# A four-half-layer decoder step on eight cores: eight landing slots and five high-part slots in place of nine and four, with one unit split earlier

## What was changed

The landing slots go from nine to eight, the slots of high parts from four to five. Unit 14, the first of the first MLP, is rounded and subtracted ahead of the first half of the new x; unit 15 stays between the halves. The second layer keeps its order.

```diff
-NSTG, NHI = 9, 4
+NSTG, NHI = 8, 5
@@ ScalarE
             split_hi(13)
             attn_hi(oT_hi[:, 6:8, :], ...)
+            split_hi(14)
 
             def to_mlp(l, rows):
                 b = U_MLP[l]
-                split_hi(b, b + 1)
+                if l == 1:
+                    split_hi(b)
+                split_hi(b + 1)
                 x_hi(f"mlp{l}", 0, rows)
                 split_hi(b + 2, b + 3)
                 x_hi(f"mlp{l}", 1, rows)
@@ VectorE
             split_lo(13)
             sum_heads("mk1", s[:, 0:512], 128, 8)
+            split_lo(14)
@@ VectorE, to_mlp
                 new_half(key, G_MLP[l], rows, 0, U_OUT[l] + 2, acc_bank((f"o{l}", 0)))
-                split_lo(b, b + 1)
+                if l == 1:
+                    split_lo(b)
+                split_lo(b + 1)
                 new_half(key, G_MLP[l], rows, 1, U_OUT[l] + 4, acc_bank((f"o{l}", 1)))
```

## What the kernel has to compute

```python
for i in range(DEPTH):                      # 2
    h = rms_norm(x, norm_mix[i])
    z = h @ (w_in_att if i == 0 else w_in_conv)
    o_self = window_attention(z) if i == 0 else gated_conv(z)
    o_x = cross_attend(rms_norm(qx), mem_k[i], mem_v[i])
    x = x + concat(o_self, o_x) @ w_out[i]
    hm = rms_norm(x, norm_mlp[i])
    x = x + square(relu(hm @ w_up[i])) @ w_down[i]      # 1024 -> 4096 -> 1024
```

## Baseline

| what | value |
|---|---|
| median of 3 runs | 346.48 us (345.37 to 358.17) |
| profiled execution | 346.37 us, its span 344.3 us |
| TensorE busy | 319.1 us, 93% |
| VectorE busy | 273.2 us, 79% |
| ScalarE busy | 255.8 us, 74% |
| loads from HBM | 100.32 MB, mean 294 GB/s |
| stretch 90 to 107 us | DMA share 0.77, 266 GB/s |
| stretch 107 to 187 us | DMA share 1.00, 333 GB/s |
| stretch 300 to 340 us | DMA share 0.66, 225 GB/s |
| load of a unit, issue to landing | 13.7 us median |
| waits of ScalarE's roundings for TensorE | 8.0 us in 8 waits, longest 2.7 us |

### Its profile

One profiled execution on the slowest core, in us unless ns is written; L12 is line 12 of the kernel. 1 busy time (PEld: TensorE's weight loads), 2 busy tenths in 40 slices (PEclk: granted clock), 3 DMA queues, 4 the chain that ended last, 5 costly groups with the idle time before them and its releaser, 6 DMA issues.

```text
span 344.3 us, 4053 instructions; the slowest of 8 cores (341.3 to 344.3 us)
## 1 busy us (share of the span) xinstructions
PE 319.1 (93%) x1526; PEld 196.4 (57%) x1526; DVE 273.2 (79%) x272; ACT 255.8 (74%) x304; POOL 29.0 (8%) x34
## 2 busy tenths in 40 slices
PE   1699898989998999999999999989899999999995
PEld 1476585446764666666666555555456566656662
DVE  2558997889668997797778879898888877987782
ACT  3397977696578897679778678998778977797760
POOL 0050003180103900000000000000000000000000
PEclk9999998999999999999999999999999999999999
DMA  6999999950389999999999999999999999999801
GB/s 128 315 341 341 303 365 326 343 185 0 124 300 301 329 313 323 326 339 345 342 338 354 343 343 342 327 324 329 356 336 337 320 347 344 330 348 345 292 5 32
DMA packets 15930, 101.39 MB, mean 294 GB/s; under 512 B 1798, under 2 KB 2822, under 8 KB 4136
## 3 DMA queue, kind: packets, MB, share of 16 engines
q1 hardware_dynamic: 15672, 100.60, 87.7%
q0 software_dynamic: 240, 0.54, 0.4%
HBM read 100.32 MB, written 0.82 MB: 294 GB/s over the span
## 4 chain that ended last, share of the span: by engine, by line
PE 61%; DVE 21%; DMA 7%; ACT 6%; SPq 3%; issue 1%; ACTq 0%; DVEq 0%
PE acc L344 11%; PE acc L346 10%; PE acc L345 10%; DVE w_lo L1004 10%; PE dn L344 8%; PE dn L345 8%; PE dn L346 8%; DMA w_stage<-wst 7%; ACT w_hi L695 3%; DVE w_lo L1009 2%; PE tp L603 1%; DVE x L1201 1%; SPq L282 1%; ACT p_s L766 1%; DVE xT_g L1018 1%
## 5 line engine op out<-in xcount | busy, mean ns | idle before, releaser
L1004 DVE TENSOR_TENSOR w_lo<-w_stage,w_hi 128x2048 fp32r<-128x2048 f32 x87 | 197.0, 2303 | 27.3 <-ACT w_hi L695 27.3
L695 ACT ACTIVATE w_hi<-w_stage 128x2048 fp32r<-128x2048 f32 (+1 forms) x91 | 165.8, 1851 | 15.9 <-PE acc L346 8.0
L344 PE MATMUL acc<-w_hi,xT_hi 128*70 128x512 f32 (+1 forms) x192 | 78.1, 407 | 6.1 <-DVE w_lo L1061 3.1
L346 PE MATMUL acc<-w_lo,xT_hi 128*70 128x512 f32 (+1 forms) x192 | 76.2, 397 | 0.0
L345 PE MATMUL acc<-w_hi,xT_lo 128*70 128x512 f32 (+1 forms) x192 | 76.2, 397 | 0.0
L344 PE MATMUL dn<-w_hi,uT_hi 128*70 128x512 f32 (+1 forms) x128 | 50.6, 395 | 0.0
L345 PE MATMUL dn<-w_hi,uT_lo 128*70 128x512 f32 (+1 forms) x128 | 50.3, 393 | 0.0
L346 PE MATMUL dn<-w_lo,uT_hi 128*70 128x512 f32 (+1 forms) x128 | 50.3, 393 | 0.0
L344 PEld LDWEIGHTS acc<-w_hi,xT_hi 128*70 128x70 f32 (+1 forms) x192 | 27.0, 141 | 25.8 <-issue 7.9
L346 PEld LDWEIGHTS acc<-w_lo,xT_hi 128*70 128x70 f32 (+1 forms) x192 | 27.0, 141 | 18.2 <-issue 0.8
L345 PEld LDWEIGHTS acc<-w_hi,xT_lo 128*70 128x70 f32 (+1 forms) x192 | 27.1, 141 | 14.9 <-issue 0.4
(11 more groups left out here) (148 smaller groups left out, 336.9 us busy)
## 6 DMA issues: line engine op xcount, KB each, us to landing
w_stage<-wst SPq DMA_DIRECT2D x91, 1024.0 KB, 13.7
w_stage<-wst SPq DMA_DIRECT2D x4, 256.0 KB, 8.0
memx<-mem SPq DMA_DIRECT2D x1, 1024.0 KB, 15.8
xhalo<-xh SPq DMA_DIRECT2D x1, 512.0 KB, 9.4
mkT<-xkT SPq DMA_DIRECT2D x2, 256.0 KB, 21.2
xvs<-xv SPq DMA_DIRECT2D x1, 512.0 KB, 16.5
con_b<-cb SPq DMA_DIRECT2D x1, 342.0 KB, 12.3
x<-xm SPq DMA_DIRECT2D x1, 280.0 KB
```

What stands on the lines that cost most here:

```text
L344: pe.matmul(out, a_hi, w_hi[:, sh, w], start=(first and j == 0), stop=False)
L346: mm = pe.matmul(out, a_hi, w_lo[:, sl, w], start=False, stop=(last and j == KU - 1))
L695: return act.activation(out, in_, ACT.Copy, **kw)
L1004: ins = dve.tensor_tensor(w_lo[:, n % NSTG, :], w_stage[:, n % NSTG, :], w_hi[:, n % NHI, :].bitcast(f32), ALU.subtract)
```

## A guess before measuring

TensorE was taken to set the MLPs' pace, with loads hardly slower (3.15 against 2.85 us a unit) and binding at the first MLP's end. 346.5 + 2.9 - 0.5 = 348.9 us; predicted 348.6, between 345.0 and 351.5 us.

## On the chip

Run time went up by 0.88%.

The changed kernel takes 350.02 us in the median against 347.17 us for the kernel before, run beside it; the ratio is 1.0088 with a 95% interval of 1.0068 to 1.0108, so about 3 us were lost (2.85 us between the medians, 3.06 us by the ratio). The medians are over eight runs each, two of them in a slower state of the chip; the ratio leaves those two out. The profiled execution took 348.44 us, its span is 346.5 us on core 2. (The kernel before has its slowest core elsewhere, core 1: its page and the rows shown ahead are of that core.

The account below looks back on a forecast made before the run.

Parts of the forecast that it names:

- the give-back behind the first MLP: Around the second output projection: the fifth high slot may give back up to 0.5 us.
- the sum of 348.9 us: Whole kernel: 346.5 us before, plus 2.9 lost in the first MLP, less 0.5 given back.
- The slack that the loads had: First MLP: slack at 173 us, none at 189 us; unit 46 landed 0.2 us before its slack was gone.
- One slot less puts each landing in the first MLP 3.1 us later: First MLP: after the pause of 69 to 86 us loads begin one unit further back, landing about 3.1 us later.
- There is slack at 173 us, the loss falls at 189 us: End of first MLP: subtractions of units 45 and 46 are on the last chain, so 2.9 us are lost.
- Between the halves of x 1.0 us is saved: Ahead of the first MLP, near 104 us: one subtraction fewer frees VectorE earlier, saving TensorE 1.0 us.
- That gain disappears in the wait for the loads: End of first MLP: the 1.0 us gained between the halves of x is spent waiting for loads.
- the slack of unit 46: End of first MLP: 0.2 us, taken off the 3.1 us delay to give 2.9 us lost.
- The fifth high slot gives back up to 0.5 us around the second output projection: Second output projection, after the first MLP: one more high slot may return up to 0.5 us.
- Later the loads regain their lead: After the first MLP: loads get ahead again, the last unit landing some 6 us early.
- The rival, that loads in a shorter queue land sooner and 1.0 us is won: First MLP: lead lost is under one unit, the 1.0 us at 104 us stays, 345.4 us; no separate chance given.

## Afterwards

### Why the prediction was right or wrong

The main cause of the loss of about 3 us (350.02 against 347.17 us, ratio 1.0088) is the ninth landing slot, which the change takes away. With eight slots alone, in the old order, the kernel took 349.94 us, ratio 1.0104, as slow as the whole change within the intervals; with nine slots under the new order it took 345.81 us, ratio 0.9961.

The prediction was 348.6 us, a loss of 2.1 us from 346.5 us; the direction and the mechanism were right. The step that failed is the give-back behind the first MLP: 0.5 us was taken off the loss for the fifth high slot, and 0.3 us more without a reason, from the sum of 348.9 us to 348.6. The runs show no give-back, and 0.3 us more was lost there instead. The slack that the loads had was misread as well, in its place and in its size. Of the 1.4 us between 348.6 and 350.02 us, 0.7 us lies in the kernel before, which took 347.17 us beside the changed kernel and 346.48 us in the three runs that the prediction started from.

- *One slot less puts each landing in the first MLP 3.1 us later, since the loads begin again one unit further back after the pause and the DMA engines are then always busy.* The mechanism holds. In the mean of the cores unit 24 lands 3.1 us later (118.3 against 115.2 us), unit 46 2.5 us later (189.5 against 187.0); counted from the first half of the new x ahead of this MLP, which came 0.6 us earlier in this execution, unit 46 is 3.1 us later (95.1 against 92.0). The rate is nearly unchanged: 340 and 342 GB/s on core 2 from 147 to 187 us, against 343 and 345. The strongest proof is a load left out late: with the load of unit 32 gone, the changed kernel took 345.54 us, ratio 0.9984; one unit of traffic pays for one slot. The page "HBM Reference" of the Trainium skill, section "Specifications (TRN2)", gives about 358 GB/s to each core when both of a pair stream; by that figure, as an estimate, a 1.05 MB unit takes 2.9 us. In this MLP the traces stay below it, 312 to 345 GB/s on core 2 in stretches of 20 us; ahead of it one slice of 8.6 us on the page of the kernel before shows 365 GB/s, above it. At 312 to 345 GB/s a unit takes 3.0 to 3.4 us, while TensorE frees a slot every 2.84 us (the mean spacing of the issues of units 26 to 46 in the kernel before).

- *There is slack at 173 us, the loss falls at 189 us.* This step failed. On core 2 the chain of the changed kernel goes through unit 36, which landed at 160.4 us, and TensorE was busy 18.99 of 20 us from 147 to 167 us and 18.49 of 20 from 167 to 187, where it lost nothing before. On the other cores TensorE first stood idle in this MLP between 166 and 177 us. The trace of the kernel before already had the sign: unit 36 landed there only 0.9 to 2.7 us before its rounding began, on every core less than the 3.1 us that were to be lost. The place hardly changes the sum: with eight slots in the old order TensorE first stood idle after 178 us on seven of the eight cores, and the stretch from the first half of x to the end of the MLP took the same 99.5 us.

- *Between the halves of x 1.0 us is saved.* The interval between the two adds shrank by 1.57 us, from 7.36 to 5.79. Part of that is not worth time: where the loads do not bind (two of them left out, at about 132 and 143 us), the MLP behind takes 89.8 us instead of the 89.5 of the kernel before, probably because TensorE has less of unit 14 behind it when the second half comes. That leaves about 1.3 us, near the forecast.

- *That gain disappears in the wait for the loads.* It does: from the first of those adds to the one after the MLP both eight-slot kernels take 99.5 us, with the early split or without, the kernel before 96.9. The net loss of 2.6 us stands against 2.9 in the forecast. The 3.1 us in it was right; the slack of unit 46 (from its landing to its subtraction, less the rounding) was put at 0.2 us from the slowest core alone, and was 0.7 us in the mean of the cores (0.05 to 1.9).

- *The fifth high slot gives back up to 0.5 us around the second output projection.* This is the step that failed by most. From the second half of x after the first MLP to the second half of x in layer 1 the cores take 51.27 us in the mean in both kernels, and the same within 0.01 us in every other kernel that was run, with four high slots or with five. ScalarE's waits for TensorE fell there from 3.1 us to nothing on core 2 (200 to 256 us), but they did not lie on the chain, which goes through the work of VectorE, ScalarE and TensorE in the order of their programs. What is lost in this stage (56.03 us before, 56.19 after) is lost ahead of that, between the two halves of x after the first MLP (4.76 us before, 4.91 after), where ScalarE waits for the landing of unit 47, 2.16 us on core 2.

- *Later the loads regain their lead.* Only in part: the second MLP lost 0.16 us in the mean, up to 0.6 us on one core. The last unit was said to land some 6 us early; in the kernel before it landed 3.4 us before its rounding on core 1 (5.4 us before its subtraction), 3.9 us in the mean of the cores, and in the changed kernel 1.9 us. So the sum that was measured is -1.57 + 4.16 + 0.16 + 0.16 = 2.9 us, where the forecast had 2.9 - 0.5, shaded to 2.1 us.

The rival, that loads in a shorter queue land sooner and 1.0 us is won, fell. In the MLP a load takes as long from issue to landing as before or longer (17.1 us against 16.3 for unit 46), and the DMA engines are as busy as before (share 0.99 to 1.01 from 107 to 187 us on core 2).

### What to carry to other kernels

A slot for landed data is not only a buffer: where the loads run at full rate and a little slower than the engine that uses them, each slot is a stock filled during a pause, and one slot less costs one unit of load time at the far end, here about 3 us. Before slots are moved from one ring to another, look which ring's wait can be seen late in the stretch, and in which direction it grows; a wait that shrinks off the critical path (ScalarE's for TensorE) is no price for one that grows on it. Look also where each unit's lead, from landing to use, is already less than one load: here that was so ten units before the wait that was seen last. Time saved in front of a stretch that the loads bind is not saved, until the loads are made fewer or earlier: of 1.3 us nothing was left with eight slots, and 0.6 us with nine.

### What the runs showed of the hardware that was not expected

The same cut in traffic gives back about a quarter of the time lost in the first MLP or nearly all of it, by where it is made. Two loads of 1 MB left out where they would have been issued at about 97 and 109 us left the DMA engines idle (share 0.58 and 0.57) and the first MLP 1.1 us shorter, the kernel at ratio 1.0074; two left out at about 132 and 143 us left no idle time, the MLP 3.9 us shorter, and gave 0.9971. An unqueued 1 MB load landed 5.1 to 5.8 us after its issue (means of the cores), in the full queue 17 us after, so a landing time is mostly waiting behind other loads, and says how much is queued rather than how fast a load is.
